# Orders within a group's projections, between two groups of the gate stage, and at the start-up, in an eight-core hybrid decoder layer

### What does this kernel compute?

```
z = h @ w_in;   ca, cb, hq, hf, hi, hgate, mq, gl = split(z)
# branch A: causal depthwise convolution of width 31
u = ca * sigmoid(cb);  c = silu(layernorm(dwconv(u)));  p_conv = c @ w_conv_out
# branch B: gated linear recurrence, in chunks of 32 positions, 4 heads
logf = log(lb + (1 - lb) * sigmoid(hf));  k = (1 - lb) * sigmoid(-hf);  q = silu(hq);  v = hi
b = cumsum(logf);  q_dec = q * exp(b);  k_inv = k * exp(-b);  k_end = k * exp(b_last - b)
o = causal(q_dec k_inv^T) v + q_dec S;   S = exp(b_last) * S + k_end^T v
p_hg = (rmsnorm(o) * silu(hgate)) @ w_hg_out
# branch C: attention of mq to 256 memory tokens
p_mem = softmax(mq mem_k^T / sqrt(128)) mem_v @ w_mem_out
x = x + rmsnorm((g0 * p_conv + g1 * p_hg + g2 * p_mem) @ w_out)      # g = sigmoid(gl)
x = x + rmsnorm((silu(rmsnorm(x) @ w_gate) * (rmsnorm(x) @ w_up)) @ w_down)
```

### What does the change do?

**Start-up.** The four x tiles of p0 and the two memory tiles get a slot each and are loaded at once, the first behind nothing, the others behind two identity matrices, a gain row and a table of vectors, with the rest of the constants behind them. GpSimd waits for x tile 1 alone before it issues weights. The weights' order is f, q, mq, v, cb, ca, memory, hgt (before: v, f, q, mq, cb, ca, memory, hgt). Normalised rows alternate between two buffers and two banks. DVE makes the norms first and the diagonal tables of the convolution after them.

**Projections.** PE's order is f and q, layer-norm sums (in p0 the norm of m0), mq, (m1), v, cb and ca, hgt. ACT follows; `ln_root` goes behind the second mq copy. DVE makes decays 0, 1, 2, centres, decay 3, scales, the first part of the scaled keys (`windows_a`), two gated inputs, the second part (`windows_b`), two gated inputs.

**Gate stage.** The last `h2_T` of a group moves into block 0 of the next but one group's turn, `h2_evac` and `h2_store` with it. In S, `post` and `pre_ffn` stand in different blocks. The squares get their own buffer (`junk2`). The first three pairs of FFN weights are issued within S, and FFN's first product waits for the store of p3's h2.

```diff
@@ PE, stage_proj
-                if G.gi == 0:
-                    norm_T("m0")
                     pe.wait_ge(*w1_in["f"].at(3))
                     pe.wait_ge(*w1_in["q"].at(3))
-                else:
-                    ln_sums(GROUPS[G.gi - 1])
...
                 if G.gi == 0:
-                    norm_T("m1")
+                    norm_T("m0")
                     pe.wait_ge(*w1_in["mq"].at(3))
+                else:
+                    ln_sums(GROUPS[G.gi - 1])
...
+                if G.gi == 0:
+                    norm_T("m1")
+                    pe.wait_ge(*w1_in["i"].at(3))
+                for tt in range(len(G.tiles)):
+                    b = next_bank()
+                    mm(bank(b), tok("i", tt)).then_inc(*proj_done.up(G.name, "v", tt))
+                    held[b] = v_ready.at(G.name, tt)
@@ PE, gate stage
+                    if G.gi >= 2 and d == 0:
+                        h2_T(GROUPS[G.gi - 2].tiles[3])
+                    if Pv and G.kind == "p" and d % 2 == 0 and d >= 2:
+                        h2_T(Pv.tiles[d // 2 - 1])
+                    if G.kind == "s" and d % 2 and d >= 3:
+                        h2_T(Pv.tiles[d // 2 - 1])
                     if Pv and d % 2 == 0:
-                        if d >= 2:
-                            h2_T(Pv.tiles[d // 2 - 1])
                         w_out_tile(Pv, d // 2)
-                if Pv:
-                    h2_T(Pv.tiles[3])
             w_out_tile(SG, 0)
+            h2_T(GROUPS[3].tiles[3])
@@ DVE, stage_proj
                 decay(0)
                 decay(1)
+                decay(2)
+                if Pv:
+                    ln_center(Pv)
+                else:
+                    norm_h("m1", gMem)
+                decay(3)
                 if Pv:
                     ln_scale(Pv)
-                decay(2)
+                if G.kind == "p":
+                    windows_a()
+                else:
+                    kends_s()
                 gated(0)
                 gated(1)
-                decay(3)
+                if G.kind == "p":
+                    windows_b()
                 gated(2)
                 gated(3)
@@ DVE, gate stage
+                    if G.kind == "s":
+                        if d % 2:
+                            post(Pv.tiles[d // 2])
+                        elif d >= 2:
+                            pre_ffn(Pv.tiles[d // 2 - 1])
@@ DVE, FFN
+                    if j == 0 and G.gi == 0:
+                        dve.wait_ge(*h2_out.at(3))
@@ POOL, start
-            pool.wait_ge(*consts_in.at("all"))
             pool.wait_ge(*x_in[1].at(1))
@@ SP, gate stage
             for G in GROUPS[1:]:
                 Pv = GROUPS[G.gi - 1]
-                if G.kind == "s":
-                    sp.wait_ge(*proj_done.at("p3", "p", 23))
-                    load3(GROUPS[0])
                 for ti in Pv.tiles:
                     x1_store(ti)
                     if ti + 2 < 17:
                         x2_load(ti + 2)
-                    if ti == Pv.tiles[0] and G.gi < 4:
-                        load2(GROUPS[G.gi + 1])
-                h2_store(Pv)
+                    if ti == Pv.tiles[0]:
+                        if G.gi >= 2:
+                            h2_store(GROUPS[G.gi - 2])
+                        if G.gi < 4:
+                            load2(GROUPS[G.gi + 1])
+                        else:
+                            load3(GROUPS[0])
+                            sp.wait_ge(*bf_done["ffn"].at(N_LATE - 2048))
+                    elif G.kind == "s":
+                        i = ti - Pv.tiles[1]
+                        sp.wait_ge(*proj_done.at("s", "p", (5, 11, 17)[i]))
+                        w3_load(i)
+            h2_store(GROUPS[3])
```

More of the change, by code:

```diff
@@ L331, in build_program @@
         bf_done = {nm: counter("bf_" + nm, 16) for nm in ("mix", "cache", "ffn")}
-        x_in = [counter("x_in%d" % i, 16) for i in range(2)]
+        x_in = [counter("x_in%d" % i, 16) for i in range(6)]
         kv_out = counter("kv_out", 16)
@@ L437, in build_program, with hbv, hbank @@
         mx4, rs4 = stat[:, 40:44], stat[:, 44:48]
-        x_slot = {"m0": 0, "m1": 1}
-        for t_ in range(17):
+        x_slot = {2: 2, 3: 3, "m0": 4, "m1": 5}
+        for t_ in (0, 1) + tuple(range(4, 17)):
             x_slot[t_] = t_ % 2
+        def hbv(n):
+            return hb2 if n in (1, 3) else hb
+        def hbank(n):
+            return 4 if n in (1, 3) else 3
         def before(n):
@@ L939, in key_windows @@
                         act.copy(kinvs[:, h, :], Kp(G, h)).then_inc(*ki_ready.up(G.name, h))
-                for tt in range(len(G.tiles)):
-                    act.wait_ge(*proj_done.at(G.name, "v", tt))
-                    act.copy(vb(tt), next_bank()).then_inc(*v_ready.up(G.name, tt))
                 if G.gi == 0:
-                    norm_evac("m0", memT[:, :, 0:128])
-                    norm_sq("m1")
+                    act.wait_ge(*setup_dve.at("nb"))
                 for h in range(4):
@@ L965, in stage_proj @@
                     act.copy(qT(G)[:, h, :], next_bank()[:, 0:Wg]).then_inc(*mq_ready.up(G.name, h))
+                    if Pv and h == 1:
+                        ln_root(Pv)
+                if G.gi == 0:
+                    norm_evac("m1", memT[:, :, 128:256])
+                for tt in range(len(G.tiles)):
+                    act.wait_ge(*proj_done.at(G.name, "v", tt))
+                    act.copy(vb(tt), next_bank()).then_inc(*v_ready.up(G.name, tt))
+                key_windows(0)
+                key_windows(1)
                 for j in range(4):
@@ new lines, in windows_b @@
+                def windows_b():
+                    D = decs[:].rearrange("p h (t c) -> p (h t) c", c=4)
+                    dve.tensor_tensor(KV4[:, :, 6:11:4, :], KV4[:, :, 3:8:4, :], D[:, :, 1:3].unsqueeze(3).to_broadcast([128, 16, 2, 32]), op=ALU.mult).then_inc(*own(G.name, "d2"))
+                    dve.wait_ge(*dve_step.at(G.name, "d2"))
+                    dve.tensor_tensor(KV4[:, :, 9, :], KV4[:, :, 6, :], D[:, :, 2].unsqueeze(2).to_broadcast([128, 16, 32]), op=ALU.mult).then_inc(*kw_ready.up(G.name, "all"))
@@ new lines, in kends_s @@
+                def kends_s():
+                    dve.wait_ge(*kinv_ready.at(G.name, 3))
+                    dve.wait_ge(*dve_step.at(G.name, "dec", 3))
+                    for h in range(4):
+                        ins = dve.tensor_tensor(kends[:, h, :].rearrange("p (c i) -> p c i", i=8), Kp(G, h).rearrange("p (c i) -> p c i", i=8),
+                                                decs[:, h, :].unsqueeze(2).to_broadcast([128, 16, 8]), op=ALU.mult)
+                    ins.then_inc(*kw_ready.up("s", "all"))
@@ L1375, in o_gate @@
+                if G.gi == 0:
+                    for mt in range(2):
+                        dve.wait_ge(*mem_ready.at("kv", mt, 1))
+                        dve.tensor_copy(Vbp[:, mt, :], kvp(2 * mt + 1)).then_inc(*vb_ready.up(mt))
+                    dve.wait_ge(*kv_out.at("all"))
             def o_gate(G, tt):
@@ L1524, in vector_program @@
                             pre_ffn(Pv.tiles[d // 2])
+            pre_ffn(GROUPS[3].tiles[3])
             post(16)
@@ L1598, in gpsimd_program @@
             root(3, 1.0 / 1024, EPS)
+            weights(W("i"), w1["i"], w1_in["i"])
+            root("m0", 1.0 / 1024, EPS)
             weights(W("cb"), w1["cb"], w1_in["cb"])
+            root("m1", 1.0 / 1024, EPS)
             weights(W("ca"), w1["ca"], w1_in["ca"])
-            root("m0", 1.0 / 1024, EPS)
             weights(wmk, wkv[0], wkv_in, 0)
             weights(wmv, wkv[1], wkv_in, 1)
-            root("m1", 1.0 / 1024, EPS)
             weights(W("hgt"), w1["hgt"], w1_in["hgt"])
+            pool.wait_ge(*consts_in.at("all"))
             def stage_proj(G):
```

227 lines of the change are left out of this document (114 added, 113 removed).

### What does the profiler show before the change?

How to read it: one execution, slowest core, us unless ns; L and a number is a source line. 1 busy time by engine, 2 the same in 40 slices (tenths; PEclk the granted TensorE clock), 3 DMA queues, 4 the chain that set the end, 5 groups by cost and what they waited for, 6 DMA issues and landing times.

```text
span 1564.4 us, 23459 instructions; the slowest of 8 cores (1541.7 to 1564.4 us)
## 1 busy us (share of the span) xinstructions
PE 1304.9 (83%) x8260; PEld 655.9 (42%) x8260; DVE 663.0 (42%) x1016; ACT 513.4 (33%) x1087; POOL 222.0 (14%) x345
## 2 busy tenths in 40 slices
PE   0887978977988645459999989768999999999997
PEld 0344434434434433224444444443444444444445
DVE  5546576576486425124554545432212222222222
ACT  2546536536546444102332323332111111111111
POOL 2423143142142112000110100110000000000000
PEclk9998988988998765679999999988999999999999
DMA  8987936935925978940555431339511021021020
GB/s 154 199 135 105 145 61 94 148 69 88 154 58 76 143 201 306 322 168 1 137 120 167 103 97 55 109 105 319 188 54 54 1 81 54 1 94 41 1 88 29
DMA packets 47518, 176.97 MB, mean 113 GB/s; under 512 B 12251, under 2 KB 13275, under 8 KB 37405
## 3 DMA queue, kind: packets, MB, share of 16 engines
q1 hardware_dynamic: 37037, 128.80, 24.6%
q0 software_dynamic: 10368, 46.67, 23.1%
HBM read 182.86 MB, written 77.20 MB: 166 GB/s over the span
## 4 chain that ended last, share of the span: by engine, by line
PE 64%; DMA 15%; DVE 8%; issue 5%; SPq 3%; ACT 3%; POOL 1%; DVEq 0%; ACTq 0%; POOLq 0%
PE Q L463 49%; PE Q L854 10%; DMA br_d<-arena 6%; SPq L1738 3%; DMA arena<-wkv 3%; DMA arena<-gains 2%; PE Q L587 2%; DMA arena<-b_kt 1%; DVE S L1417 1%; DMA arena<-b_late 1%; DVE stat L1389 1%; DVE arena L1380 1%; ACT arena L881 1%; PE Q L815 1%; DMA arena<-x_all 1%
## 5 line engine op out<-in xcount | busy, mean ns | idle before, releaser
L463 PE MATMUL Q<-arena 128*128 128x512 bf16 (+3 forms) x5096 | 962.7, 351 | 122.3 <-DVE arena L1510 39.0
L463 PEld LDWEIGHTS Q<-arena 128*128 128x128 bf16 x5096 | 470.2, 103 | 611.5 <-issue 180.9
L1549 DVE TENSOR_TENSOR arena<-arena,Q 128x512 bf16<-128x512 f32 (+1 forms) x110 | 66.8, 608 | 274.6 <-PE Q L463 273.8
L854 PE MATMUL Q<-arena 128*128 128x512 bf16 x748 | 162.3, 379 | 0.0
L1210 ACT ACTIVATE arena<-Q 128x512 f32<-128x512 f32 (+1 forms) x110 | 58.6, 533 | 289.8 <-PE Q L463 287.3
L1560 POOL TENSOR_SCALAR stat<-stat 128x1 f32<-128x1 f32 x70 | 21.2, 302 | 919.6 <-ACT arena L881 918.9
L1177 ACT ACTIVATE arena<-Q 128x512 f32<-128x512 f32 (+1 forms) x120 | 63.5, 533 | 211.7 <-PE Q L463 168.0
L1510 DVE SCALAR_TENSOR_TENSOR arena<-arena,Q 128x512 f32<-128x512 f32 (+1 forms) x120 | 70.9, 605 | 123.3 <-PE Q L463 79.7
L854 PEld LDWEIGHTS Q<-arena 128*128 128x128 bf16 x748 | 73.1, 98 | 88.1
L881 ACT ACTIVATE arena<-Q 128x1024 bf16<-128x1024 f32 x34 | 34.8, 1022 | 166.7 <-PE Q L854 119.2
L587 PE MATMUL Q<-arena 64*64 64x512 bf16 x992 | 73.1, 441 | 0.4 <-issue 0.4
(11 more groups left out here) (166 smaller groups left out, 1106.4 us busy)
## 6 DMA issues: line engine op xcount, KB each, us to landing
b_late<-w_late POOLq DMA_DIRECT2D x27, 1024.0 KB, 14.7
arena<-x_all SPq DMA_DIRECT2D x34, 512.0 KB, 4.5
arena<-b_late SPq DMA_DIRECT2D x10, 1024.0 KB, 20.0
arena<-b_late SPq DMA_DIRECT2D x8, 1152.0 KB, 14.5
x_d<-arena SPq DMA_DIRECT2D x17, 512.0 KB, 2.8
arena<-x_d SPq DMA_DIRECT2D x17, 512.0 KB, 3.2
y<-arena SPq DMA_DIRECT2D x17, 512.0 KB, 2.6
arena<-b_late SPq DMA_DIRECT2D x13, 512.0 KB, 19.5
```

What stands on the lines that cost most here:

```text
L463: ins = pe.matmul(out, lhsT=a, rhs=b, start=(start and i == 0), stop=(stop and i == n - 1))
L854: ins = pe.matmul(bank(b), lhsT=act3(j)[:, 128 * tt:128 * tt + 128], rhs=wfd[:, j, 512 * hf:512 * hf + 512], start=(j == 0), stop=(j == 21))
L1549: dve.tensor_tensor(act3(j)[:, 0:G.W], sg3(j % 2)[:, 0:G.W], bank(2 * (j % 2) + 1)[:, 0:G.W], op=ALU.mult).then_inc(*act_ready.up(G.name, j))
```

### What were the times without the change?

| what | value |
|---|---|
| runs | 1555.86, 1556.12, 1746.05 us; median 1556.12 |
| profiled execution | 1565.99 us; span of core 6 1564.4 us |
| spans of the 8 cores | 1541.7 to 1564.4 us |
| PE, DVE, ACT, POOL busy | 83%, 42%, 33%, 14% of the span |
| stage 1, with s | 0 to 683 us |
| gate stage, S | 683 to 987 us, 987 to 1063 us |
| FFN | from 1063 us |

### What happened to the run time?

Change in run time: -1.6%.

The changed kernel takes 1532.92 us (median of 4; 1530.81 to 1537.55); the kernel before, run beside it, took 1555.86 to 1562.37, and one execution of it in the chip's slower state, 1746.05, is left out of the ratio. The ratio is 0.9842, interval 0.9801 to 0.9884, so some 25 us less. Its profiled execution spans 1536.0 us, and another core is the slowest.

A forecast was written before the change was run, and what follows sets the result against it. FFN was taken as PE-bound (busy 490 of 501 us), the rest to be won from PE's waits. Stage 1 +12 and gate stage -27.6 gave -15.6: 1550 profiled, 1540 us forecast, range 1519 to 1556.

The forecast's parts named there:

- Gate stage, -27.6: Gate stage through S to FFN's start: -2.9 and -6.2 at group ends, -18.5 in S, in all -27.6 us.
- The deferred transposes: Gate-stage group ends: each loses 6.2 us that deferral saves; -2.9 where the moved h2 store holds ACT.
- the shorter period: Stage S: a period of two column blocks falls from 13.5 to 11.2 us, four times: -9 us.
- The h2 store: Gate stage: p0's moved h2 store delays ACT's copy by 7 us; PE loses 3.3 us (bounds 0 and 7).
- FFN's wait: End of S: PE's 9.23 us wait for FFN weights shrinks, 4 us left for the last h2 store: -5.
- Start-up, -2.5: Kernel start: GpSimd's weights begin some us earlier while x tiles share the engines: -2.5 us, bounds -5 and +2.
- The converting copy, +4.2 in p1 and in p2: Prompt groups p1, p2: the 1 MB conversion, issued near 194, slows the attention store's tail: +4.2 us each, bounds 0 and 11.2.
- rival B: Prompt groups: the conversion displaces the whole attention store, 11.2 us per group; total +10, 1566 us. Chance 0.07.
- Projections otherwise, +1.2, +1.2, +3 and +1: Projections of p1, p2, p3, s: key waits go, but PE waits longer for the store: +1.2, +1.2, +3, +1 us.
- D: Projections: key waits return because the scale waits for ACT's root until 204; up to 17 us more, 1557. Chance 0.05.
- C: Gate stage: h2 stores give back its gain, p2's stretch +0.8, S only -10; total -3.4, 1553 us. Chance 0.2.
- A: Gate stage pays in full with 10.2 us periods, attention store undisturbed, start-up -5: together -39, 1517 us. Chance 0.2.

The follow-up runs named there:

- The part alone: The kernel before with only the change's gate-stage part; start-up and projections as before: ratio 0.9821.
- wlate: The changed kernel with GpSimd's weights held until the last constant has landed: 1533.84 us, one execution.
- halflate: Changed kernel with early h2 stores, one converting copy left at a group's end, and GpSimd's weights held until the last constant has landed: ratio 0.9668.
- piece: The changed kernel with each prompt group's converting copy issued some 17 us sooner, behind the second head's decay: ratio 1.0003.
- h2early: The changed kernel with deferred h2 stores first in their group on SP's queue, the last ahead of the third FFN weight pair: ratio 0.9729.
- vfirst: The changed kernel with v ahead of mq in p1 to s and the layer norm's root ahead of the mq copies: ratio 0.9705.
- mid: Changed kernel with v ahead and early h2 stores, mq moved later, between the second and third pair of convolution projections: ratio 0.9767.
- defer: The changed kernel with the two converting copies at each prompt group's end issued with the next one, some 37 us later: ratio 0.9684.
- half: The changed kernel with early h2 stores and, in p0 to p2, one of two group-end converting copies issued with the next one: ratio 0.9626.

### Why was the prediction right, and where it was not?

The time lay in the range, 7 us below the forecast, and the gain was larger than forecast. By steps:

- **Gate stage, -27.6: right.** The part alone gives -26.7, the change -30.6 + 3.5 = -27.1. The deferred transposes and the shorter period came as reckoned (10.35 us undisturbed; 11.2 was taken as a mean). The h2 store held ACT 11 us and PE 4.6 (3.3 predicted); in S it did so once more (5.2 us), which I had not named; FFN's wait was 8.1, not 4. The early stores bring back 13.7 of these by the medians. The parts agree too (medians; in brackets the terms of the sum that fall into them). From the first gate tanh of a group to that of the next, p1's turn lost 6.8 us (6.2), p2's 2.6 (2.9), p3's 4.8 (4.5), S and the FFN together 11.5 (14), and p0's 1.6 (nothing).
- **Start-up, -2.5: mis-sized**, and outside its bounds (-5 to +2). p0 ended 7.9 us sooner. I had priced only the first issue. The row to read was the DMA share: in the first 20 us the engines were busy 0.59 of the time before (first line) and 0.87 after (second), both on core 6, and the stream of weights keeps them full from there to about 90 us in both.

```profile
0.00:20.00 20.00, 0.94 (x8) 0.85 (x9) 13.55 (x14) 2.80 (x5) 5.26 (x16) 1.00 0.59 123
```

```profile
0.00:20.00 20.00, 2.63 (x20) 2.05 (x20) 5.85 (x8) 7.74 (x12) 8.44 (x22) 1.00 0.87 237
```

  That is 5.6 us of full transfer. In p0 the conv weights then released PE at 68.46 us, not 76.85. In the full change little of it seems to reach the end ("wlate" and "halflate").
- **The converting copy, +4.2 in p1 and in p2: the step that failed.** The copy did move forward, but not far enough: 36.4 us after the store's issue (187.47 and 151.09), where I had reckoned with 194, 33 us after. The store was all but done, and no slower than before. That the forecast held in spite of this term is in part luck: the price was too low as well, and the late place hid it. At 33 us the copy would still have met the 145 packets that the store had left at 185 us, and cost about the 9.8 us estimated under "piece", more than twice my value and above the 9.5 from which rival B decides. No run put the copy there; 17 us sooner it cost 10.7, 11.7 and 6.3 us.
- **Projections otherwise, +1.2, +1.2, +3 and +1: right in kind, the size not settled.** The keys' waits went and the wait on the store doubled, as worked out. The old order against the new is some 6 us by the medians, near this sum of 6.4 without the copy's term. But from before to the change stage 1 lost 8.8 us and p0 alone 7.9, so by that pair the projections cost nothing; the two differ by as much as stage 1 moves by itself. In s the wait on mq grew from 8.8 to 14.7 us on core 6, yet from p3's hgt to that of s the median fell from 94.8 to 92.5.

Of the rivals, D did not come (no wait on keys is left), nor C (the turn of p2 gained 2.6 us, and S in spite of its extra wait). A's free gate stage came only with the early stores: gate stage and FFN of "h2early" are 40.8 us below those of before, where A had 40.4. B did not come, as the copy was late.

So the two misses, about -5 at the start and -8 in the copy's term, point the same way, and with the right gate stage they are enough for the measured difference being larger (25 us, not 16). How much of the first counts in the end depends on the wait on the store, so the split between the two is not shown.

### What carries over to other kernels?

When a step is moved, ask what it issues on another queue, and whether a transfer that someone waits for is under way then: 17 us of place for one 1 MB copy cost all of this change's gain. Behind other work that is ready, a wait for a transfer costs an engine that runs in order less ("vfirst"), but only as far as that work is ready itself ("mid" lost 21 us); the store is best issued early. The early h2 stores brought another 13.7 us by the medians, half of what the change did. A gain at the start may be lost in a later wait that is set by something with a pace of its own.

### What did the runs show of the hardware?

Two busy DMA queues took turns packet by packet (171 to 170 on core 3), though those of one were larger, so that the queue with smaller packets got 0.98 MB against 1.27 in 16.4% against 82.6% of the engines' time. In p1 of core 3 the same 512 KB store landed 15.9 us after its issue when no converting copy was issued with it ("defer"), 27.1 with one ("half"), 37.2 with two (the change) and 46.9 with a third ("piece"): some 10 us for each. In all four an older copy ran beside it for the first 11 to 17 us.

The scaled-key operation on DVE (L1358 before, L1364 after) took 2.81 us in p1 to p3 before and 1.75 after, the form unchanged. In p1 before, GpSimd was multiplying at the time (first line below); after, it sat idle from 188.0 to 214.15 us around the second line. Core 6 before, core 3 after:

```profile
219.97 9.49 POOL L1628 TENSOR_TENSOR arena<-arena,hgb 128x512 f32<-128x512 f32 x4
```

```profile
201.36 1.75 DVE L1364 TENSOR_TENSOR arena<-arena,dsuf 128x1536 bf16<-128x1536 bf16 x1
```

GpSimd's multiplication got shorter as well: four in 9.49 us before, 1.26 each after. The Trainium skill says in "SBUF — State Buffer", section "Who interferes with whom", that a VectorE instruction with two inputs in SBUF contends with a GpSimd instruction that reads SBUF; these rows agree with it.
